# Delta rounds of a two-block layer: two low-part splits placed behind level updates, the decayed keys behind all level masks

**Trace summary.** How to read it: one execution, slowest core, us unless ns; L and a number is a source line. 1 busy time by engine, 2 the same in 40 slices (tenths; PEclk the granted TensorE clock), 3 DMA queues, 4 the chain that set the end, 5 groups by cost and what they waited for, 6 DMA issues and landing times.

```text
span 2471.2 us, 38827 instructions
## 1 busy us (share of the span) xinstructions
PE 2347.9 (95%) x13858; PEld 1960.9 (79%) x13858; DVE 1695.4 (69%) x3032; ACT 1130.6 (46%) x2115; POOL 882.5 (36%) x806
## 2 busy tenths in 40 slices
PE   8999999999999999999999999998888989999997
PEld 6788777777887887789999999876666678866676
DVE  7762245555599687877888767799989973356754
ACT  5433234443333235876655633443433453356653
POOL 4100011221100000017767675778777710125422
PEclk9999998999999999999999999999999989999999
DMA  5322211113322447997998999899999922631241
GB/s 192 94 94 94 96 65 53 53 53 112 103 90 93 142 145 261 412 388 234 357 359 323 323 400 349 315 394 396 396 395 395 389 78 95 183 103 60 65 154 43
DMA packets 171672, 515.51 MB, mean 209 GB/s; under 512 B 25264, under 2 KB 37680, under 8 KB 170640
## 3 DMA queue, kind: packets, MB, share of 16 engines
q1 hardware_dynamic: 120224, 347.75, 39.4%
q0 software_dynamic: 46560, 139.10, 15.4%
q10 hardware_dynamic: 4752, 26.92, 2.7%
HBM read 454.45 MB, written 54.53 MB: 206 GB/s over the span
## 4 chain that ended last, share of the span: by engine, by line
PE 66%; DVE 16%; DMA 10%; issue 3%; POOL 2%; ACT 2%; SPq 0%; DVEq 0%; ACTq 0%
PE ps L2243 65%; DMA work<-hidden 7%; DVE work L1972 3%; DMA ring<-dram_stream 2%; DVE ring_lo L2003 1%; PE ps L2838 1%; DVE act_lo L2010 1%; DMA work<-dram_stream,acts 1%; DVE work L1998 1%; DVE work L1846 1%; DVE work L1838 1%; DVE work L1840 1%; POOL acts L750 1%; POOL work L759 1%; POOL work L824 1%
## 5 line engine op out<-in xcount | busy, mean ns | idle before, releaser
L759 POOL DMA_INDIRECT work<-dram_stream,acts x256 | 339.6, 1327 | 392.4 <-PE ps L2243 232.1
L2243 PE MATMUL ps<-x_hi,down_hi 128*128 128x384 f32 (+1 forms) x1120 | 400.6, 358 | 4.3 <-DVE ring_lo L1818 4.3
L2243 PE MATMUL ps<-x_hi,ring_lo 128*128 128x384 f32 (+1 forms) x1136 | 399.9, 352 | 0.0
L2243 PE MATMUL ps<-x_lo,down_hi 128*128 128x384 f32 (+1 forms) x1120 | 393.8, 352 | 0.0
L1972 DVE SCALAR_TENSOR_TENSOR work<-work,acts 128x1024 f32<-128x1024 f32 x254 | 325.2, 1281 | 20.0 <-DMA work<-dram_stream,acts 14.1
L1123 ACT ACTIVATE down_hi<-ring 128x1024 fp32r<-128x1024 f32 x128 | 135.7, 1060 | 321.2 <-PE ps L2243 320.2
L2243 PE MATMUL ps<-xn_lo,w_hi 128*128 128x512 f32 x704 | 275.7, 392 | 0.0
L2243 PE MATMUL ps<-xn_hi,w_hi 128*128 128x512 f32 x648 | 263.4, 407 | 8.7 <-ACT work L1356 7.1
L2243 PE MATMUL ps<-xn_hi,ring_lo 128*128 128x512 f32 x664 | 261.7, 394 | 0.0
L2243 PE MATMUL ps<-up_hi,act_hi 128*128 128x512 f32 x512 | 212.7, 415 | 48.8 <-DVE act_lo L2010 48.0
L2243 PE MATMUL ps<-work 128*128 128x128 f32 (+8 forms) x2456 | 239.8, 279 | 7.0 <-ACT work L1039 1.6
(11 more groups left out here) (490 smaller groups left out, 4715.2 us busy)
## 6 DMA issues: line engine op xcount, KB each, us to landing
ring<-dram_stream SPq DMA_DIRECT2D x529, 512.0 KB, 6.8
gate_matrix<-work ACTq DMA_DIRECT2D x4, 4096.0 KB, 16.1
work<-gate_matrix SPq DMA_DIRECT2D x16, 1024.0 KB, 17.2
work<-hidden SPq DMA_DIRECT2D x28, 512.0 KB, 15.9
hidden<-acts SPq DMA_DIRECT2D x36, 256.0 KB
look_values<-acts ACTq DMA_DIRECT2D x24, 256.0 KB, 6.1
hidden_looked<-acts SPq DMA_DIRECT2D x44, 128.0 KB
hidden<-work SPq DMA_DIRECT2D x20, 256.0 KB
```

What stands on the lines that cost most here:

```text
L759: pool.indirect_dma_start(ROW[:, n % ROWS, :], None, up_rows, bass.IndirectOffsetOnAxis(ap=ROW_IDX[:, 1 - second, col:col + 1], axis=0))\
L2243: return nc.tensor.matmul(o, lhsT, rhs, start=start, stop=stop, skip_group_check=True)
```

**Timings so far.**

| | before |
|---|---|
| median of 3 runs | 2479.86 us (2471.47 to 2483.51) |
| the profiled execution: its time, its span | 2473.01 us, 2471.2 us |
| TensorE matmul busy | 2347.9 us (95%) |
| VectorE busy | 1695.4 us (69%) |
| ScalarE busy | 1130.6 us (46%) |
| GpSimd busy | 882.5 us (36%) |
| mean granted clock of TensorE | 0.98 |

**Computes.**

```python
decay = where(tril, exp(where(tril, diff, 0.0)), 0.0)
lower = where(strict, einsum("bhnid,bhnjd->bhnij", k_beta, k) * decay, 0.0)
t_inv = triangular_solve(eye + lower, eye)          # (I + L)^-1
u = t_inv @ v_beta
w = t_inv @ (k_beta * exp(gc)[..., None])
attn = where(tril, einsum(q, k) * decay, 0.0)
def step(state, inp):
    v_new = u_i - w_i @ state
    o = (q_i * exp(g_i)) @ state + a_i @ v_new
    k_dec = k_i * exp(g_last - g_i)                 # the decayed keys
    state = state * exp(g_last) + k_dec.T @ v_new
    return state, o
...
o = rmsnorm(o, dn_norm_w) * silu(z)                 # the gated output
y_b = o @ w_dn_up
```

**Change tried.** The low parts of the gated output of the round before were written for both heads directly behind `upper_kq`, ahead of level 1; they are now written one head behind the update of level 1 and the other behind the update of level 5. On GpSimd the decayed keys of both heads, which stood between the masks of levels 2 and 3, now stand behind the mask of level 5. The step table of GpSimd's semaphores is put in the same order, and the low parts of the last round are written behind the rounds as before.

```diff
-        dG = [Steps(sem(f"delta_pool_{p}"), [], ["mask", "lk1", "lk2", "kdec"] + [f"lk{l}" for l in range(3, LEVELS - 1)])
+        dG = [Steps(sem(f"delta_pool_{p}"), [], ["mask"] + [f"lk{l}" for l in range(1, LEVELS - 1)] + ["kdec"])
               for p in range(2)]
@@ GpSimd
                         g_.tensor_tensor(s.lkd, s.ltd, over(BLOCK_D[:, l, :], 1, TT), ALU.mult).then_inc(dG[p].sem, 1)
                     each(lk)
-                    if l == 2:
-                        each(kdec)
+                each(kdec)
@@ VectorE
-            def z_low(r):
-                for h in (2 * r, 2 * r + 1):
-                    x_low(X_DELTA, h, Z, Z_HI, Z_LO)
+            def z_low(h):
+                x_low(X_DELTA, h, Z, Z_HI, Z_LO)
@@
                 for fn, steps in ((vb, 2), (bkk, 1), (diff, 1), (lower, 1), (level0, 2),
                                   (t1, 1), (upper_kq, 1)):
                     each(fn, steps)
-                    if r and fn is upper_kq:
-                        z_low(r - 1)
                 for l in range(1, LEVELS):
@@
                     each(up)
+                    if r and l in (1, 5):
+                        z_low(2 * r - 2 + l // 5)
                     if r == HEADS // 2 - 1 and l in (2, 3, 4):
                         hid_low(l - 2)
@@
-            z_low(3)
+            z_low(6)
+            z_low(7)
```

**Estimate beforehand.** The bound was taken to be the chain of small tiles handed between TensorE, VectorE, ScalarE and GpSimd, not an engine's load. 6.4 us of gap plus 3.4 us of clock made 9.8 us less than 2479.86 us: 2470 us, range 2462 to 2480.

**Effect.** The kernel now needs 0.61% less time.

| | before | after | ratio, 95% interval |
|---|---|---|---|
| median, first comparison (8 runs each) | 2476.86 us | 2464.85 us | 0.9939 [0.9911, 0.9967] |
| median, second comparison (35 and 12 runs) | 2482.99 us | 2468.03 us | 0.9950 [0.9919, 0.9981] |
| the profiled execution: its time, its span | 2473.01, 2471.2 us | 2470.49, 2468.7 us | |
| mean granted clock in it | 0.98 | 0.975 | |

The changed kernel is 0.5 to 0.6% faster by the ratios, which compare all the runs and not the two medians, and 12.0 and 15.0 us faster in the medians. The two profiled executions show only 2.5 us of it, which goes with the clock: the one after had the lower clock of the two and was the second slowest of its eight. Executions at a much lower clock, four of the 14 with only the keys moved (2502 to 2509 us at 0.958 to 0.962), are left out of every median, mean and ratio.

The account below looks back on a forecast made before the run.

Parts of the forecast that it names:

- the clock term: Rounds 1 to 3, behind the gap: full clock would save 6.7 us; half counted, 3.4 us, since the drop may move.
- The gap term: Rounds 1 to 3: TensorE no longer waits for the level-1 update behind two splits; 2.1 us a round, 6.4 us in all.
- The keys: GpSimd's key scaling, 1.48 us a head, would next hold the level-3 mask without the splits; moved, it shouldn't lengthen the chain.
- The new places: Behind the level-1 and level-5 updates: one split of at most 1.28 us each, fitting VectorE's 2.06 us wait between levels.
- the rival in which VectorE and GpSimd stretch each other there: In the new places, with a longer clock drop in the rounds: 6.4 us given back twice over, near 2487 us; held unlikely.
- Round 0: The first of four rounds of two heads; nothing was counted for it.

**Why the direction was right and the sizes of both terms were not.**

The prediction said 2470 us, 9.8 us less than before, as 6.4 us of a removed gap and 3.4 us of clock, and held a change within 0.5% for likelier than a larger one. Measured were 12.0 us less in the medians of one comparison (0.9939, 0.9911 to 0.9967) and 15.0 us in those of the other (0.9950, 0.9919 to 0.9981): faster beyond the noise, by 0.5% or a little more.

**The main cause.** Two low-part splits on VectorE stood ahead of the level-1 update in rounds 1 to 3, and TensorE was idle for 2.1 us a round. That idle time cost twice: itself, and the granted clock behind it. With the splits alone moved, the mean fell by 13.0 us, as much as with the whole change within the noise. Over 12 and 35 executions on one chip the whole change took 11.1 us off the mean; by a straight line of time over clock, 7.7 us of it go with the mean clock, which rose from 0.9751 to 0.9796, and 3.4 us are left at the same clock. With the kernel before left as it was, and only 12 idle products put into the gap of each of the three rounds, the mean fell by 8.8 us and the clock rose to 0.9798, though the update came as late as ever. That shows that the idle gap by itself costs clock.

**The step that failed: the clock term.** The prediction took stretches at 0.50, 0.67 and 0.66 behind the gap from one trace, got 6.7 us, and halved it, since the drop might move elsewhere. The runs gave 7.7 us (2.4 to 12.9) with the whole change and 8.0 us (4.8 to 11.0) with the filled gap; only the second rules 3.4 us out. Even the full 6.7 us was counted low. These stretches of 4 us beside the counted ones were under full clock too, in the same trace (length, PE busy, PEclk, DMA share, GB/s):

```profile
424.00:428.00 4.00, 1.87 (x47) 0.72 0.63 237
484.00:488.00 4.00, 1.87 (x47) 0.90 0.73 246
548.00:552.00 4.00, 3.92 (x117) 0.92 0.01 2
```

With them it is at most 8.5 us, less what fell into the idle gap itself. And that trace was of an execution of 2473 us at a clock of 0.98, while the 35 of the kernel before average 2481.2 us at 0.9751.

**Where the clock was gained is open.** The prediction allowed that the drop might move, and in the traces it did. Taken over stretches of 4 us from 356 to 600 us, length times the missing share of clock comes to 17.0 us in the profile before, 11.9 us with the gap filled, but 18.8 and 39.2 us in the two of the whole change and 20.5 us with the splits alone. With the splits moved, the drop behind the gap is gone, and longer ones stand behind the new waits for issue: some 20 us at 0.50 in round 1 of two of the three profiles. So no profile of the changed kernel shows the rounds at a higher clock; the gain in clock is shown by the means over many executions alone, and none of the slower executions of the kernel before was profiled.

**The gap term was too large.** The 6.4 us of waiting for the update did go to nothing, but 3.6 us of waits for issue came in its place (3.1 us in the second profile, 4.6 us with the splits alone); the kernel before has none in any round. 6.4 less 3.6 is 2.8 us, and at the same clock 3.4 us (0.9 to 5.9) were measured, so the two agree. In rounds 1 to 3 these waits show only where the gap is gone or shorter, and not where it was filled with idle products. The traces say what ends them: a packet of 16384 bytes on the DMA queue that the profile calls "instruction". In the round 3 of the profile after, TensorE stopped at 540.08 us inside a row of like products, the packet moved from 539.90 to 540.86 us, and TensorE went on at 542.27 us. All 13 issue waits of the rounds, in five profiles, end 1.25 to 1.46 us behind the landing of such a packet. In the profile before, the packet of round 3 moved from 543.18 to 544.16 us, while TensorE waited for the update until 544.87 us: the old gap hid it. Two microseconds of the core's DMA engines 0.96 busy with loads of weights stand ahead of the 2.19 us wait; whether they delay the packet was not tested. The Trainium skill, in "Runtime: NRT & Kernel Launch", section "Instruction fetch mechanics", says that an engine's instructions are fetched in blocks over a DMA queue of its own and that this is mostly hidden; the packets agree with the blocks, and the 2.19 us show a case where it wasn't hidden.

**Why the sum came close.** The gap term was 3.0 us too large and the clock term 4.3 us too small, by the 3.4 and 7.7 us above. The 9.8 us are near the 11.1 us of the means because the two errors go against each other, and that is luck.

**The keys.** The prediction named the keys as the next thing to hold the mask of level 3 once the splits were gone, with no price. They hold nobody: with only the splits moved no engine waits for them, and the mean was 13.0 us less, with both moved 11.1 us, no difference beyond the noise. Their move is worth something only with the splits left in place: then the splits no longer run beside the keys, take 1.71 instead of 2.55 us a pair, the wait falls from 6.4 to 3.9 us, and the mean was 7.1 us less (0.9967, 0.9938 to 0.9996). So the two halves of the change take the same gap away, and don't add.

**The new places.** One split of at most 1.28 us was to fit into 2.06 us; it takes 0.69 us there, and nobody waits for it. No engine waits for the keys in their new place either, so the rival in which VectorE and GpSimd stretch each other there did not come.

**Round 0.** The prediction counted nothing for it. Both profiles of the changed kernel have 0.50 in its levels, where the one of before has 1.00. It is no mark of the change: with only idle products added in rounds 1 to 3, which leaves round 0 as it was, it had a stretch at 0.50 as well, behind a wait for issue of 2.25 us. All five profiles other than that of before have such a wait in round 0. In the one of before the packet landed at 366.94 us, and TensorE came to the same products only at about 368.7 us, an estimate from their place in a row of 32; in the profile after it landed at 366.67 us and TensorE was there at 366.93 us. Why the execution before came later stays open; chance can't be ruled out with a single profile.

**What to carry to other kernels.**

Work that nobody reads soon goes behind the short operation that the next engine waits for, even when both are on an engine with idle time. An idle gap of TensorE among small matmuls can cost clock besides its own length: here 6.4 us of gaps went along with some 8 us of clock (4.8 to 11.0), by what filling them brought. A gap can also hide something, here the arrival of instructions, that comes out when it is closed and leaves gaps of its own. And where the clock wanders from run to run, compare many executions by time and clock, not two traces: the two traces here showed 2.5 us of some 12, and a second trace of the changed kernel was 6.0 us longer than the one of before.

**What the runs showed of the hardware.**

- Behind a wait of 2.1 us of TensorE between rows of small matmuls its clock went from 1.00 to 0.50 for 3 to 10 us; products of the identity in the gap kept it at 1.00 there in three rounds of three. The issue waits show the same: in the profile after, TensorE was busy for 1.01 of the 2 us from 366 to 368, and from 370 to 372 the clock was 0.54; behind waits of 1.26 and 1.30 us it stayed at 0.50 for some 20 us in two other profiles. It also drops without such a wait: in the profile before it was 0.50 from 392 us, behind two stretches of 4 us with TensorE busy for 3.78 and 3.94.
- TensorE can stand still for its own instructions: all 13 waits for issue in the rounds, 0.40 to 2.25 us long, end 1.25 to 1.46 us behind the landing of a packet of 16384 bytes on the instruction queue.
- 0.001 of mean clock over the span goes with 1.7 us of time, of the 2.5 us that it would be if all 2470 us went with TensorE's clock.
- A split of 128x512 on VectorE (two inputs) takes 0.68 to 0.69 us alone, and up to 1.5 us beside GpSimd's multiplication of 128x512, which itself takes 1.48 instead of 1.03 us. Two splits and two multiplications together took 3.45 us (424.26 to 427.71 us), and one behind another they would take 3.4 us by the times alone. The Trainium skill, "SBUF — State Buffer", section "SBUF: two separate sides", says that VectorE with two inputs and GpSimd share a pair of ports that one of them holds for its whole instruction; that each of the two got longer agrees, and so does this sum. With one split beside two multiplications it is 2.49 us (420.09 to 422.58 us, with the splits alone moved) against 2.75 us, so it holds roughly.
